# One drain of GpSimd removed ahead of the last scatters of a mixture-of-experts stage

### What is the reference?

```python
combine = jnp.sum(jax.nn.one_hot(eid, N_EXPERTS) * wts[..., None], axis=1)   # 2 of 32 experts per token
out = jnp.zeros_like(h2)
for e in range(N_EXPERTS):
    he = jax.nn.silu(h2 @ w_gate[e]) * (h2 @ w_up[e])
    out = out + combine[:, e:e + 1] * (he @ w_down[e])
x = x + out.reshape(shp)
...
y_prompt = _rmsnorm(xp, norm_final)[:, N_META:]
y_sample = _rmsnorm(xs, norm_final)
```

### What was edited?

The change takes out `pool.drain()`, which stood between the last gather of sums (block 31) and the wait for the nine tile loads. Nothing else is changed.

```diff
@@ -2571,7 +2571,6 @@
                 pool.wait_ge(x.q.sum_ok.sem, x.q.sum_ok.at(x.n + 1))
                 pool.wait_ge(x.q.sum_out.sem, x.q.sum_out.at(16 * x.n))
                 gather_sum(pool, x.q, x.p, block_of(j + 2).id)
-            pool.drain()
             final.loaded(pool)
             for j in range(28, 32):
                 x = block_of(j)
```

### What does the profiler show before the change?

One profiled execution on the slowest core, in us unless ns is written; L12 is line 12 of the kernel. 1 busy time (PEld: TensorE's weight loads), 2 busy tenths in 40 slices (PEclk: granted clock), 3 DMA queues, 4 the chain that ended last, 5 costly groups with the idle time before them and its releaser, 6 DMA issues.

```text
span 991.0 us, 14779 instructions
## 1 busy us (share of the span) xinstructions
PE 948.0 (96%) x5400; PEld 820.3 (83%) x5400; DVE 691.9 (70%) x1037; ACT 490.7 (50%) x890; POOL 190.5 (19%) x154
## 2 busy tenths in 40 slices
PE   5999999998999999999999998899999999999991
PEld 4889999998999999999888887577777777777750
DVE  7467767689453544636656666779999999999873
ACT  7578777432422232223323222256666666665872
POOL 2000000000000000000030001324546464555214
PEclk9999999999999999999899999999999999999996
DMA  7104676523755644556623226999999999999991
GB/s 250 51 25 141 164 176 140 168 88 119 228 146 150 158 137 118 156 142 202 229 102 128 94 82 256 328 416 413 415 415 414 412 404 409 396 415 413 391 360 59
DMA packets 123643, 230.66 MB, mean 233 GB/s; under 512 B 71660, under 2 KB 84518, under 8 KB 114878
## 3 DMA queue, kind: packets, MB, share of 16 engines
q1 hardware_dynamic: 108102, 202.69, 59.0%
q0 software_dynamic: 15408, 26.97, 7.3%
q10 hardware_dynamic: 72, 0.20, 0.0%
HBM read 205.33 MB, written 53.63 MB: 261 GB/s over the span
## 4 chain that ended last, share of the span: by engine, by line
PE 81%; DVE 9%; DMA 4%; ACT 4%; issue 2%; SPq 0%; POOL 0%; POOLq 0%; DVEq 0%; ACTq 0%
PE psum L1150 25%; PE psum L2321 12%; PE psum L2067 10%; PE psum L2411 8%; PE psum L2325 5%; PE psum L2259 3%; DVE xi L956 2%; DVE it L954 2%; PE psum L1173 1%; PE psum L2002 1%; PE psum L1255 1%; DVE acc L898 1%; PE psum L1242 1%; PE psum L1248 1%; PE psum L1259 1%
## 5 line engine op out<-in xcount | busy, mean ns | idle before, releaser
L1150 PE MATMUL psum<-hh,wh 128*128 128x350 f32 x672 | 223.3, 332 | 2.7 <-issue 2.7
L1150 PE MATMUL psum<-hh,wl 128*128 128x350 f32 x672 | 217.9, 324 | 0.0
L1150 PE MATMUL psum<-hl,wh 128*128 128x350 f32 x672 | 217.3, 323 | 0.0
L1150 PEld LDWEIGHTS psum<-hh,wh 128*128 128x128 f32 x672 | 127.7, 190 | 4.0 <-issue 2.9
L1150 PEld LDWEIGHTS psum<-hl,wh 128*128 128x128 f32 x672 | 127.4, 190 | 0.9
L1150 PEld LDWEIGHTS psum<-hh,wl 128*128 128x128 f32 x672 | 127.2, 189 | 0.0
L2297 DVE TENSOR_TENSOR wgu_lo<-wgu,wgu_hi 128x1536 fp32r<-128x1536 f32 x60 | 105.4, 1759 | 17.7 <-ACT wgu_hi L2292 17.7
L2292 ACT ACTIVATE wgu_hi<-wgu 128x1536 fp32r<-128x1536 f32 x60 | 89.2, 1488 | 1.6 <-DMA new_ssm_sample<-s_in 1.6
L2321 PE MATMUL psum<-wgu_hi,xgt_hi 128*128 128x512 f32 x180 | 85.6, 475 | 0.0
L1694 POOL IOTA r_iw<- 128x8 f32 x1 | 0.1, 142 | 413.1 <-DMA mixer_rows<-th 413.1
L856 DVE TENSOR_TENSOR wl<-wst,wh 128x1024 fp32r<-128x1024 f32 x28 | 34.3, 1225 | 60.6 <-ACT wh L630 60.5
(11 more groups left out here) (352 smaller groups left out, 1882.4 us busy)
## 6 DMA issues: line engine op xcount, KB each, us to landing
wgu<-w_gate SPq DMA_DIRECT2D x34, 1024.0 KB
wgu<-w_up SPq DMA_DIRECT2D x34, 1024.0 KB
wd<-w_down SPq DMA_DIRECT2D x34, 1024.0 KB
wst<-w_in SPq DMA_DIRECT2D x28, 512.0 KB, 4.1
ck<-qkv_rows SPq DMA_DIRECT2D x9, 702.0 KB
qkv_rows<-acc SPq DMA_DIRECT2D x12, 520.0 KB, 6.1
xb<-x SPq DMA_DIRECT2D x8, 512.0 KB, 4.2
wo<-w_out SPq DMA_DIRECT2D x8, 512.0 KB, 6.8
```

The costliest lines, as they stand in the source:

```text
L1150: ins = mm(ps[:, c, 0:ZC], w[:, kk, :], a[:, kk, c * ZC:(c + 1) * ZC], start=(kk == 0 and q == 0), stop=(kk == KD - 1 and q == 2))
```

### How fast was the old version?

| | |
|---|---|
| median of 3 runs | 991.77 us (989.87 to 992.78) |
| the profiled execution | 992.78 us, span 991.0 us |
| TensorE matmul busy | 948.0 us (96%) |
| VectorE / ScalarE busy | 691.9 us (70%) / 490.7 us (50%) |
| GpSimd busy | 190.5 us (19%), 154 instructions |
| software DMA queue (GpSimd's) | 26.97 MB, 7.3% of 16 engines |
| chain that ended last | PE 81%, DVE 9%, DMA 4%, ACT 4%, issue 2%, POOL 0% |

### What happened to the run time?

Slower: a run takes 0.62% more time than it did.

The changed kernel takes 1000.59 us (median of 8 runs, 995.98 to 1004.26) where the kernel before takes 992.89 us beside it (8 runs). The medians are 7.7 us apart. The ratio, worked out over the runs, is 1.0062, with a 95% interval of 1.0039 to 1.0087: 6.2 us slower, between 3.9 and 8.6. The profiled execution took 1000.56 us with a span of 998.8, 7.8 us more than the span of before.

A forecast was written before the change was run, and what follows sets the result against it. From 930 us the prediction saw the chain run through TensorE, the sum-row load, ScalarE, VectorE and the last scatter of sums, not GpSimd's drain; 991.8 minus 0, give or take some tenths, gave 991.6 us, range 989.5 to 993.2.

The forecast's parts named there:

- the old drain was hidden: Before the tile-load checks: drain ends near 950.2 us, last check at 953.4, so removal leaves first scatter at 954.4.
- the fourth scatter waits for VectorE, not for GpSimd: Last scatter of sums, on the chain: waits for VectorE's row sum ending at 958.66 us, so earlier scatters would hardly help.
- 991.8 minus 0: Whole kernel: the removed drain saves nothing from 991.8 us, give or take some tenths for one instruction less.
- almost wholly a wait beside another wait: The removed drain's 11.44 us from 938.8 us: no real cost, since GpSimd would stand in the load checks instead.
- strongest way to the other side: First three scatters start 2 to 3 us earlier, fourth lands after 3.3 us, not 6.38: about 988.7 us; faster 0.09.

The follow-up runs named there:

- behind 135 software DMAs: Changed kernel with 28 one-row software DMAs of 256 bytes added in the front, no drain put back: 994.2 us beside 990.55 of before (one run).
- behind 201: Changed kernel with 94 one-row software DMAs of 256 bytes added in the front, no drain put back: 997.11 us beside 992.29, ratio 1.0037.

### Why was the prediction wrong?

**The main cause.** The removed drain did work that was owed, and its removal moved that work to a place where all wait for it. Each engine ends the kernel's block with a drain; GpSimd's took 1.204 us with the drain that stood ahead of the wait for nine tile loads in place and 8.879 us without it, while the last write to the output started 0.23 us apart (987.04 and 987.27 us). The 7.675 us between the drains are the 7.8 us between the spans; over 8 runs the ratio is 1.0062 (1.0039 to 1.0087), about 6 us.

**That the cost goes by the software DMAs since the last drain** is shown by moving the drain. With it behind 7 of the 107, the end drain took 8.301 us for the other 100; behind 50, it took 4.789 us for 57; before the change, 1.204 us for 13; with none, 8.879 us for 107. Four points lie on 0.14 us + 0.082 us each, and the two middle ones were forecast from the outer two. A drain behind 94 added one-row DMAs, all landed, took 7.742 us, also 0.082 each.

**Right: the old drain was hidden.** The prediction held that the drain (11.44 us, until 950.2) ended 3.2 us before the last check of the tile loads, so that its removal would free nothing. It freed nothing: the first scatter behind it starts at 954.85 us instead of 954.38, and the last check stands at 953.9 instead of 953.4, though nothing held GpSimd but these checks from 942.3 us on.

**Right: the fourth scatter waits for VectorE, not for GpSimd.** The prediction added that the scatter of sums on the path to the end waits for a row sum of VectorE and would not start earlier. It started at 961.29 us behind a row sum that ended at 960.53, as before with 959.42 and 958.66.

**Wrong: "991.8 minus 0".** This is the step that failed: the sum held no term for the work of the removed drain at the next one, and that term is 7.675 us. The prediction called the 11.44 us "almost wholly a wait beside another wait" and let them vanish with the instruction. The drain held GpSimd for 10.2 us behind the end of its last gather's issue (940.0 to 950.2), and transfers under way explain only part of that. These are the DMA queues (packets, MB, share of 16 engines) from 940 to 945.9 us:

```profile
q1 hardware_dynamic: 508, 1.91, 80.5%
q0 software_dynamic: 144, 0.52, 21.6%
```

And from 945.9 to 950.2 us, where only SyncE's queue is left:

```profile
q1 hardware_dynamic: 470, 1.69, 100.1%
```

The last packet of GpSimd's queue ended at 945.8 us, and the drain went on for 4.4 us with nothing of its own under way. By the price of 0.082 us, 94 DMAs are 7.8 us of work; it was hidden behind the loads there, and it went to the next drain. The prediction read the drain that was taken out and not the one behind it: the end drain of 1.204 us stood in the trace of before, with SyncE's at 7 ns beside it. A drain of GpSimd of over a microsecond at a point where all its transfers had landed, and the 4.4 us above, were the signs that a drain is more than a wait. The Trainium skill, "VectorE: DVE Perf Modes", section "The DRAIN you can't avoid", speaks of drains in the preamble and postamble that the runtime adds, of about 12 ns on all five engines. The drains at the start of this kernel are near that on four engines (7 to 10 ns) and not on GpSimd (187 ns). Of those that end the changed kernel's block only SyncE's is so short (7 ns): VectorE's takes 63 ns, ScalarE's 80, TensorE's 2,085 and GpSimd's 8,879. Whoever carries the 12 ns over to these misses the growth; the measurement decides.

**Wrong: the strongest way to the other side.** It was sought at the scatters, which would start earlier and find an emptier queue (988.7 us), so the only alternative considered to no change was a gain. The chance of 0.06 for slower had no mechanism behind it.

**The simple repair of the theory fell too.** That a drain costs nothing but the count would make many small drains free in idle time. With one in each of 28 blocks the kernel took 1060.07 us (ratio 1.0623): behind the issue of the gather ahead each drain took 2.5 to 9.4 us with mostly 3 DMAs to count, and ended 0.5 to 0.7 us after the last packet of the software queue. The same shows in the one drain behind 7 DMAs: 12.2 us, of which 0.7 came after the last packet. A drain therefore has two parts, a wait for the transfers under way and the count, and they overlap in part: in the kernel before 10.2 us passed with 5.8 of wait and 7.8 of count, in the one with a drain behind 50 DMAs 9.2 us with 6.5 and 4.2. The rule of the overlap is open.

### What carries over to other kernels?

Before a drain of GpSimd is removed, look for the next one, that at the end of the kernel included: what the first no longer works off, the next does, and the last stands before the end of the kernel with nothing to hide it. In this kernel, with 107 software DMAs, one drain of GpSimd in a long idle wait near the end is worth 7.7 us of the profiled tail and about 6 us of the kernel's time; a drain in each round of a loop of gathers cost far more (6.2% of the time) than it could save. And compare the tails of two traces behind the last instruction of work first: a busy table and a chain that stop there do not show such a drain, as it counts as sequencer time.

### What did the runs show of the hardware that was not expected?

- A drain of GpSimd that starts when all has landed takes 0.14 us and 0.082 us for each software DMA since the drain before: 1.204 us for 13, 4.789 for 57, 8.301 for 100, 8.879 for 107. For 94 DMAs of one row of 256 bytes it took 7.742 us, so the size hardly matters (the others move up to 128 rows of 4 KB).
- It also waits for transfers under way: 28 drains in a loop, most with 3 DMAs to count, took 2.5 to 9.4 us from the end of the issue ahead, and one behind 7 DMAs 12.2 us; all 29 ended 0.5 to 0.7 us after the last packet of the software queue.
- The cost does not rise without end: behind 135 software DMAs the drain at the end took 3.1 us (one run), behind 201 7.6 us, behind 107 8.9. Whether the count starts anew at 128 wasn't tried by itself.
- A drain's record starts before the work ahead of it is done: the one removed from 938.8 us, while the gather ahead of it ran until 940.0. The Trainium skill, "Perfetto Trace Analysis", section "Sequencer-only Instruction (DRAIN, etc)", has the record begin once all semaphores are satisfied and execution starts; that agrees with these numbers, as this drain waits for no semaphore, and means that the length of a drain's record is not its own cost alone.
